# Feed-forward openings reordered, down-phase weight loads issued by ScalarE, the last pair's sums spread over the down phase

### What is the reference?

```python
def rmsnorm(x, g):
    y = x * lax.rsqrt(jnp.mean(x * x, axis=-1, keepdims=True) + EPS)
    return y * g

def sq_relu_mlp(xn, w1, w2):                 # w1 1024 x 4096, w2 4096 x 1024
    h = jax.nn.relu(jnp.einsum('btd,df->btf', xn, w1))
    return jnp.einsum('btf,fd->btd', h * h, w2)

# per layer:  x = x + mixer(rmsnorm(x));  x = x + sq_relu_mlp(rmsnorm(x), w1, w2)
```

### What does the change do?

In the openings of both feed-forward parts, `low_of` of products 0 to 3 moves from GpSimd to VectorE, as do the sums of squares; the first pair's weight sums (`weigh`) move from VectorE to GpSimd and earlier. In the first layer their raw weights get a place and a load of their own. The third and fourth sums are made earlier, and product 6's parts are made after the up phase has begun. The norm is reduced in two parts of 1024 and 64 columns instead of two halves. The tiles of the parts get other places (`SIDES`). In the down phase, the loads of the weight units and of hidden block 0 are issued by ScalarE instead of SyncE; the last pair's `combine`, its high and low parts and its late stores move behind groups of the down phase.

The diff, cut to its core; `stage_recurrent`, ahead of the second feed-forward part, is changed in the same way as `stage_out_projection`, with `weigh` at its tile 5:

```diff
@@ -2514,8 +2521,13 @@
                 d.load_x(sp, i)
             for i in range(2, XPARTS):
                 d.load_x(sp, i)
-            for u in range(4, KD + 2):
+            for u in range(4, KD):
                 d.load(sp, u, u % 2, u)
+                if u == 4:
+                    for t, at in enumerate((AT_RAW0, AT_RAW1)):
+                        sp.dma_start(d.view(at, KD * P), a["w_units"][U_MLP[0] + t]).then_inc(d.first_in[t], 16)
+            for t in range(2):
+                d.load(sp, U_MLP[0] + 2 + t, t, KD + t)
 
         @block.gpsimd
         def _(pool):
@@ -2531,22 +2543,10 @@
             for n in range(KD):
                 if n + 2 < KD:
                     d.split_low(pool, HOME_OUT, n + 2, n % 2)
-                if 1 <= n < KD - 1:
-                    d.sum_up(pool, n, 0)
-                if n == KD - 2:
-                    for i in range(3):
-                        mlp.weight_low(pool, 0, i)
-                for i in ((1, 2) if n % 2 else (0,)):
-                    mlp.low_of(pool, i, n // 2)
-                if n == KD - 2:
-                    for i in (3, 4):
-                        mlp.weight_low(pool, 0, i)
-            for kp in range(KP):
-                mlp.low_of(pool, 3, kp)
-            for i in (5, 6):
-                mlp.weight_low(pool, 0, i)
-            for kp in range(KP):
-                mlp.low_of(pool, 6, kp)
+                for x in ((), (0, 1), (2, 3))[n] if n < 3 else ():
+                    mlp.weigh(pool, 0, x)
+                for i in {4: (0, 1), 5: (2,), 6: (3, 4), 7: (5, 6)}.get(n, ()):
+                    mlp.weight_low(pool, 0, i)
 
         @block.scalar
         def _(act):
@@ -2563,10 +2563,12 @@
                 nc.scalar.activation(d.out_row(k, 0)[:, 0:TS], psf[:, TS * k:TS * (k + 1)], ACT.Copy).then_inc(own_high, 1)
             act.wait_ge(d.par_in, 16)
             for n in range(KD):
+                if n == 4:
+                    for i in range(3):
+                        mlp.weight_high(act, 0, i)
                 if n == KD - 1:
-                    for i in range(5):
-                        if i == 3:
-                            act.wait_ge(d.made, n)
+                    act.wait_ge(d.made, n)
+                    for i in (3, 4):
                         mlp.weight_high(act, 0, i)
                     act.wait_ge(last_read, 2)
                     for kp in range(KP - 1):
@@ -2577,15 +2579,13 @@
                 act.wait_ge(d.taken[n % 2], n // 2 + 1)
                 if n % 2 == 0:
                     mlp.first_rows(act, n // 2)
-                d.square(act, n, 0)
                 for i in ((2, 3) if n % 2 else (1,)):
                     mlp.high_of(act, i, n // 2)
+                d.square(act, n, 0)
             mlp.high_of_row(act, 4, KP - 1)
             mlp.high_of_row(act, 5, KP - 1)
             for i in (5, 6):
                 mlp.weight_high(act, 0, i)
-            for kp in range(KP):
-                mlp.high_of(act, 6, kp)
 
         @block.tensor
...
@@ -2668,27 +2668,35 @@
                 if n == 0:
                     d.split_high(dve, HOME_OUT, 0, 1, 1)
                 if n == KD - 1:
-                    for x in range(4):
-                        mlp.weigh(dve, 0, x)
-                    for i in (4, 5):
-                        for kp in range(KP - 1):
-                            mlp.low_of_row(dve, i, kp)
+                    dve.wait_ge(last_read, 1)
+                    mlp.fourth(dve, KP - 2)
+                    mlp.low_of(dve, 3, KP - 2)
+                    dve.wait_ge(last_read, 3)
+                    for kp in range(KP - 1):
+                        mlp.low_of_row(dve, 4, kp)
                 dve.wait_ge(d.made, n + 1)
                 nc.vector.tensor_tensor(d.x[:, n, :, :], d.x[:, n, :, :], ps[n % 2][:, :, 0:CH], ALU.add
                                         ).then_inc(d.taken[n % 2], 1)
                 if 0 < n < KD - 2:
                     d.split_high(dve, HOME_OUT, n % 2, (n + 2) // 2, n + 1)
                 dve.wait_ge(d.taken[n % 2], n // 2 + 1)
+                kp = n // 2
                 if n % 2 == 0:
-                    mlp.first(dve, n // 2)
+                    mlp.first(dve, kp)
+                    mlp.low_of(dve, 0, kp)
                 else:
-                    mlp.second(dve, n // 2)
-                    mlp.third(dve, n // 2)
+                    mlp.second(dve, kp)
+                    mlp.third(dve, kp)
+                    mlp.low_of(dve, 1, kp)
+                    mlp.low_of(dve, 2, kp)
+                    if kp != KP - 2:
+                        mlp.fourth(dve, kp)
+                        mlp.low_of(dve, 3, kp)
+                if n:
+                    d.sum_up(dve, n, 0)
+            mlp.low_of_row(dve, 4, KP - 1)
             for kp in range(KP):
-                mlp.fourth(dve, kp)
-            d.sum_up(dve, KD - 1, 0)
-            for i in (4, 5):
-                mlp.low_of_row(dve, i, KP - 1)
+                mlp.low_of_row(dve, 5, kp)
         return mlp
 
 
...
                 load_even(n + 2)
-            if n == UPS - 1:
-                for i in range(NPROD):
-                    if i < NPROD - 1 or not layer:
-                        sp.wait_ge(m.up_made, NPROD * n + i // 2 + 1)
-                        load_hidden(0, i)
             early_stores(n)
         sp.wait_ge(m.up_made, NPROD * UPS)
-        if layer:
-            load_hidden(0, NPROD - 1)
-        late_stores(UPS - 1)
         for i in range(NPROD):
-            load_hidden(1, i)
-        for g in range(DOWNS):
-            sp.wait_ge(m.part_low, 4 * g + 4)
-            load(m.first_unit + 2 * UPS + g + 2, g % 2)
-            b = g // KP
-            if g % KP == KP - 1 and b + 2 < NBLK:
-                for i in range(NPROD):
-                    sp.wait_ge(m.part_made, NPROD * g + i + 1)
-                    load_hidden(b + 2, i)
+            load_hidden(sp, 1, i)
+        for b in range(NBLK - 2):
+            for i in range(NPROD):
+                sp.wait_ge(m.part_made, NPROD * (KP * b + KP - 1) + i + 1)
+                load_hidden(sp, b + 2, i)
...
@@ -3058,14 +3068,13 @@
         m.low_of_parts(pool, 0, 3)
         for r in (3, 4):
             m.hidden_low(pool, 0, r)
-        for x in range(2):
-            combined_low(UPS - 1, x)
-
         for g in range(DOWNS):
             b, k = g // KP, g % KP
             if g < DOWNS - 1:
                 for x in range(2):
                     m.low_of_parts(pool, g + 1, x)
+            if g in (2, 3):
+                combined_low(UPS - 1, g - 2)
             if b < LAST:
                 for r in ((), (0,), (1, 2), (3, 4))[k]:
...
@@ -3127,8 +3141,14 @@
                 m.weight_high(act, n, 6)
                 combined_high(n - 1, 1)
             copy(n, 0)
+            if n == 0:
+                for kp in range(KP):
+                    m.high_of(act, 6, kp)
             if more:
                 m.weight_high(act, n + 1, 0)
+            else:
+                for i in range(2):
+                    load_hidden(act, 0, i)
             copy(n, 1)
             if n == 0:
                 root(0)
@@ -3136,19 +3156,28 @@
                 m.weight_high(act, n + 1, 1)
                 m.weight_high(act, n + 1, 2)
             else:
-                m.high_of_parts(act, 0, 0)
-                m.high_of_parts(act, 0, 1)
-                m.hidden_high(act, 0, 0)
-            if n == 0:
-                root(1)
+                for i in range(2, 4):
+                    load_hidden(act, 0, i)
+                for x in range(2):
+                    m.high_of_parts(act, 0, x)
+                act.wait_ge(m.up_made, NPROD * n + 3)
+                for i in range(4, 6):
+                    load_hidden(act, 0, i)
             copy(n, 2)
             if more:
                 m.weight_high(act, n + 1, 3)
+            else:
+                load_hidden(act, 0, 6)
+            if n == 0:
+                m.weight_high(act, 1, 4)
+                root(1)
             relu(n, 0)
             relu(n, 1)
             square(n, 0)
-            if more:
+            if more and n:
                 m.weight_high(act, n + 1, 4)
+            elif n:
+                m.hidden_high(act, 0, 0)
             square(n, 1)
             relu(n, 2)
             if more:
@@ -3156,14 +3185,13 @@
             else:
                 m.hidden_high(act, 0, 1)
             square(n, 2)
-        relu(UPS - 1, 3)
-        combined_high(UPS - 1, 0)
-        square(UPS - 1, 3)
         m.high_of_parts(act, 0, 2)
         m.high_of_parts(act, 0, 3)
-        for r in range(2, 5):
+        relu(UPS - 1, 3)
+        m.hidden_high(act, 0, 2)
+        square(UPS - 1, 3)
+        for r in (3, 4):
             m.hidden_high(act, 0, r)
-        combined_high(UPS - 1, 1)
 
         def next_rows(k):
             for o in (2 * k, 2 * k + 1):
@@ -3175,7 +3203,7 @@
                 d.square(act, o, 1)
 
         def unit_high(slot):
```

(125 more changed lines are left out.)

133 lines of the change are left out of this document (63 added, 70 removed).

### What does the profiler show before the change?

The page is one execution under the profiler, slowest core; times in us unless marked ns, Lnnn a source line. Parts: engine busy times, 40 slices in busy tenths (PEclk is TensorE's granted clock), DMA queues, the critical chain, the costliest instruction groups (busy, mean ns, idle before and its releaser), DMA issues.

```text
span 2632.6 us, 46713 instructions
## 1 busy us (share of the span) xinstructions
PE 2457.1 (93%) x17446; PEld 2276.8 (86%) x17446; DVE 1775.4 (67%) x2942; ACT 1256.9 (48%) x2318; POOL 1419.6 (54%) x948
## 2 busy tenths in 40 slices
PE   7999999989878899996999989998979999799999
PEld 6668788856668899996999989997969999799999
DVE  5368775446557777776787776656477777577877
ACT  5348884866434455553333343345345555333322
POOL 4114550027348666655777773233666666577775
PEclk9989999989888999998999999999989999999999
DMA  5402332635451455555535312133124555635352
GB/s 150 139 21 74 98 92 92 216 86 151 144 198 40 133 166 177 179 176 208 209 119 208 125 33 90 69 127 127 43 77 166 170 182 176 241 137 210 131 196 101
DMA packets 171515, 360.57 MB, mean 137 GB/s; under 512 B 29621, under 2 KB 69685, under 8 KB 171013
## 3 DMA queue, kind: packets, MB, share of 16 engines
q1 hardware_dynamic: 166810, 352.31, 39.4%
q10 hardware_dynamic: 4480, 5.27, 0.6%
HBM read 251.19 MB, written 127.38 MB: 144 GB/s over the span
## 4 chain that ended last, share of the span: by engine, by line
PE 59%; DVE 4%; POOL 3%; issue 2%; DMA 2%; ACT 2%; SPq 1%; DVEq 0%; ACTq 0%; POOLq 0%
PE d_ps L3282 24%; PE d_ps L3234 23%; PE d_ps L2404 11%; DMA unit_raw<-w_units 1%; PE d_ps L3634 1%; POOL row_parts L2801 1%; POOL plain_tail L2431 1%; POOL row_parts L2937 1%; DVE row_parts L2770 1%; DMA row_parts<-hidden_parts 0%; SPq L2965 0%; SPq L2986 0%; DVE row_parts L3762 0%; DVE weight_rows L2837 0%; POOL plain_tail L3041 0%
## 5 line engine op out<-in xcount | busy, mean ns | idle before, releaser
L3282 PE MATMUL d_ps<-row_parts,weight_parts 128*128 128x272 f32 x5376 | 686.8, 291 | 40.0 <-DVE x_t L3390 29.7
L3234 PE MATMUL d_ps<-row_parts,weight_parts 128*128 128x272 f32 x5376 | 686.0, 291 | 40.2 <-POOL row_parts L2801 22.9
L3282 PEld LDWEIGHTS d_ps<-row_parts,weight_parts 128*128 128x128 f32 x5376 | 683.8, 191 | 42.9 <-issue 38.0
L3234 PEld LDWEIGHTS d_ps<-row_parts,weight_parts 128*128 128x128 f32 x5376 | 683.7, 191 | 42.1 <-issue 32.7
L3390 DVE TENSOR_TENSOR x_t<-x_t,d_ps 128x544 f32<-128x544 f32 (+1 forms) x512 | 394.6, 786 | 131.0 <-PE d_ps L3282 125.8
L2404 PE MATMUL d_ps<-row_parts,weight_parts 128*128 128x364 f32 (+1 forms) x1944 | 338.7, 335 | 28.6 <-DVE row_parts L2626 12.0
L2404 PEld LDWEIGHTS d_ps<-row_parts,weight_parts 128*128 128x128 f32 x1944 | 330.1, 191 | 34.3 <-issue 19.6
L2856 POOL TENSOR_TENSOR weight_parts<-unit_raw,weight_parts 128x512 fp32r<-128x512 f32 x128 | 169.9, 1328 | 235.2 <-ACT weight_parts L2852 235.2
L2922 ACT ACTIVATE weight_parts<-unit_raw 128x512 fp32r<-128x512 f32 x128 | 80.2, 627 | 410.3 <-DVE unit_raw L2902 393.4
L2926 POOL TENSOR_TENSOR weight_parts<-unit_raw,weight_parts 128x512 fp32r<-128x512 f32 x128 | 176.5, 1379 | 158.8 <-ACT weight_parts L2922 155.0
L2937 POOL TENSOR_TENSOR row_parts<-row_parts 128x1088 fp32r<-128x1088 f32 x80 | 203.3, 2558 | 22.0 <-ACT row_parts L2932 21.9
(11 more groups left out here) (400 smaller groups left out, 3997.4 us busy)
## 6 DMA issues: line engine op xcount, KB each, us to landing
unit_raw<-w_units SPq DMA_DIRECT2D x160, 512.0 KB, 4.2
row_parts<-hidden_parts SPq DMA_DIRECT2D x144, 544.0 KB, 8.3
hidden_parts<-plain_tail SPq DMA_DIRECT2D x224, 272.0 KB, 4.8
hidden_parts<-own_rows SPq DMA_DIRECT2D x64, 272.0 KB, 4.8
unit_raw<-w_in SPq DMA_DIRECT2D x48, 256.0 KB, 2.8
proj_rows<-rows SPq DMA_DIRECT2D x32, 256.0 KB, 2.0
s_win<-win_cache SPq DMA_DIRECT2D x2, 3968.0 KB
proj_rows<-rows SPq DMA_DIRECT2D x36, 128.0 KB, 1.8
```

The lines of the kernel that those rows point to most:

```text
L3234: last = nc.tensor.matmul(out[:, c, :], m.ring(i, e)[:, P * kp:P * (kp + 1)], m.side(i, f, kp)[:, HC * c:HC * (c + 1)], start=(i in (0, 1, ...
L3282: last = nc.tensor.matmul(out[:, c, :], m.part_slot(g, i, e)[:, P * q:P * (q + 1)], m.hidden_row(b, i, f)[:, at:at + HC], start=(i in (0, ...
```

### How long did it take before?

| | before |
|---|---|
| median of three runs | 2631.69 us (2629.42 to 2631.89) |
| the profiled execution | 2634.41 us |
| its span | 2632.6 us |
| TensorE busy | 2457.1 us, 93% |
| VectorE busy | 1775.4 us, 67% |
| ScalarE busy | 1256.9 us, 48% |
| GpSimd busy | 1419.6 us, 54% |
| mean granted TensorE clock | 0.966 |

### What was expected?

TensorE was taken to bound the kernel; 15 us and 20 us from the two layers' up openings plus 28 us from the down openings made 63 us, so 2569 us, 8 times in 10 between 2552 and 2600 us.

### Faster or slower?

The edit saved 1.1% of the run time.

| | before | after |
|---|---|---|
| median | 2631.79 us (2629.42 to 2637.0, four runs) | 2600.75 us (2597.36 to 2610.02, four runs) |
| the profiled execution | 2634.41 us | 2603.81 us |
| its span | 2632.6 us | 2601.9 us |
| TensorE busy | 2457.1 us | 2455.2 us |

The kernel became faster: the ratio is 0.9885, with a 95% interval of 0.9853 to 0.9916. That is 31 us, where 63 us were forecast, and the time lies just outside the range.

A forecast was written before the change was run, and what follows sets the result against it.

The forecast's parts named there:

- the up openings: First pair of each up phase: 5 us idle left of 18 and 23; with the clock 15 and 20 us back.
- The places: Nearly all feed-forward idle time, about 40 us per line, lies at each up phase's first pair and down phase's first groups.
- The down openings: First groups of each down phase: 7 us idle left of 19 to 20; with the clock 14 us back per layer.
- The clock: Products after a gap run slowly, 24 matmuls in 4.93 against 3.36 us; gains counted in both up and down openings.
- The way to the other side: ScalarE's waits delay high parts 0.6 us in all 64 down groups; openings gain 30 us; 2640 us; slower over 0.2%: 0.05.

### Why was the prediction wrong, and where it was right?

**Main cause of the outcome.** The kernel gained 31 us. With the up openings changed and the down phase as before it took 2621.99 us against 2633.09 us, so the up openings bring about 9.5 us by the ratio of 0.9964, and the down phase the other two thirds, about 21 us. The down phase gains because two gaps per layer disappear from TensorE's first two down groups. One, of 9.1 and 8.5 us, was VectorE's wait for the third group's weights, whose load stood in SyncE's queue behind the stores of GpSimd's last low parts and nine hidden loads. The other, of 5.5 us in each layer, was VectorE combining the last up pair. A new gap of 8.4 and 8.6 us in front of the first down product takes part of this back.

**The places** were forecast right. The four openings held about 78 of the 80 us of idle time that the two feed-forward phases had, and it is there that time was won.

**The down openings** were forecast at 28 us, with 7 us of idle time left for each layer. The idle time fell by 17.5 us and the busy time by 5.9 us; the granted clock of the first down opening, from 1190 to 1240 us, rose from 0.83 to 0.90 of full speed. That is 23.4 us by the profile. 10.6 and 10.8 us of idle time were left. Three things differ from the forecast.

- It named the queue and the earlier sums together. With the weight loads alone put back into SyncE's queue the kernel took 2606.81 us, with the last pair's sums and stores alone put back 2607.85 us; the 9 us gap came back in neither. One of the two was enough for that gap.
- It said that the last pair's combining leaves VectorE. It stayed on VectorE and moved behind the first four groups' additions; with it put back ahead of the down groups, waits of 3.2 and 1.7 us for VectorE came back in the first layer.
- It left the remaining wait to transfers sharing bandwidth. They do cause it, but through the stores and at another place: a new gap of 8.4 and 8.6 us in front of the first down product. The hidden block's nine loads of 544 KB, moved to ScalarE's queue, run beside SyncE's stores, which then land after 10.5 us instead of 4.2 us. The low part's store takes 12.6 us, and ScalarE stands 10.3 us in front of a copy that waits for it. With these loads alone put back into SyncE's queue, behind the earlier stores, the kernel took 2591.08 us, a ratio of 0.9839 (0.9812 to 0.9865) against 0.9885 (0.9853 to 0.9916). So this one piece of the change costs about 10 us, of which 7.1 us stand in the down products' idle time; the two intervals overlap by a little. The Trainium skill, in "DMA: Bandwidth & Descriptors", section "Queues, rings and completion order", says that each DMA engine takes turns between the queue rows it has work for, packet by packet. By that rule a second queue takes its share from the first, and the trace agrees: the stores land after 10.5 us beside the second queue's loads and after 4.2 us without them.

**The up openings** were forecast at 35 us with the clock. This is the step that failed: "I leave 5 us of idle time per opening". The waits add up to 15.4 us in the first layer and 11.9 us in the second, where the kernel before had 17.6 and 22.7 us. So 13 us of idle time were won where 31 us were counted. The sum took VectorE's operations between its last addition and the last opening row as about nine short ones, covered by three products of TensorE, with nothing late before them. The trace has twelve, which end 14.5 us behind it, and shows three things. By the profile the up openings gave back 12 us (13 us of idle time, less 0.8 us more busy time) instead of 35 us.

- VectorE comes late to its last addition: it starts at 835.2 us, when TensorE had gone on from that tile at 828.2 us. TensorE's first wait, 7.55 us, ends with low parts that are made right behind this addition. Sums of squares, the earlier tiles' fourth sums and lows stand ahead of it, much of it GpSimd's work before. The kernel before was nearly as late (837.6 us), so only 2 us were won there in the first layer.
- VectorE's last five lows take 8.92 us, 1.78 us each. With GpSimd kept idle during them they took 3.56 us, or 0.71 us each. The Trainium skill, in "SBUF — State Buffer", section "SBUF: two separate sides", states that VectorE and GpSimd share a port pair: when VectorE's operation has two inputs in SBUF and GpSimd's reads SBUF, whichever starts first holds the pair for the whole instruction and the other waits. The five lows have two such inputs, and the trace agrees: 1.78 us beside GpSimd, 0.71 us without.
- Behind the lows come the next pair's weight sums, the mean of the norm and a reciprocal of 6.54 us. Keeping GpSimd idle cut the first layer's wait for the mean from 5.39 to 0.69 us and yet left the time at 2601.04 us, because the wait moved to the gather behind the reciprocal, and in the second layer to a later weight load. VectorE's order still bounds these openings; a version with a shorter list was not tried.

**The clock** was to give back some microseconds at each opening. It did so in the down phase (busy 686.8 to 680.9 us) and not in the up phase (686.0 to 686.8 us): in the first layer's opening the granted clock was 0.77 both before (828 to 865 us) and after (838 to 870 us). In the second layer's it rose from 0.69 (1902 to 1941 us) to 0.83 (1890 to 1930 us), and yet the busy time of that up phase did not fall (341.6 to 342.9 us). The first 48 matmuls behind a gap take 7.9 to 9.0 us after the change, where 24 took 4.8 to 5.6 us behind a gap and 3.36 us without one before.

**The way to the other side,** ScalarE stalling in all 64 down groups, did not happen: behind the openings the down products have 1.1 us of idle time in all. ScalarE did stall for a transfer, but once per layer, in the last up pair.

**What stays open.** The groups of feed-forward and projection products became 35.4 us shorter by the page, the profiled span 30.7 us, so 4.7 us were lost elsewhere in that execution. About 3 us of these are TensorE's waits before the norm's small matmuls, which grew from 0.8 to 3.9 us. The rest, under 2 us, was not traced, and is less than what repeated runs differ by: the changed kernel's own four spread over 12.7 us.

### What carries over to other kernels?

When work moves to another engine, add up that engine's whole list up to the operation that TensorE waits for, at the durations it has beside the other engine, and look at how late it already is. Moving the hidden loads to a second queue added no bandwidth here: at their busiest around this turn the transfers moved 430 GB/s with two queues and 437 GB/s with the hidden loads in one. Ask which stores a moved load will run beside, and who waits for those. When two repairs reach the same wait, test each alone before giving either the credit.

### What did the runs show of the hardware?

- VectorE's operations of 128 by 544 with two inputs in SBUF take 0.71 us alone and 1.78 us while GpSimd runs its own, as five of them took 3.56 and 8.92 us; GpSimd's 128 by 512 operations go from about 1.28 to 1.77 us in the same stretches.
- VectorE's reciprocal of 128 by 1024 takes 6.54 us, while the reading of the mean from PSUM, of the same size, takes 1.22 us. Everything in VectorE's list behind it waits: the gather that TensorE needed started only when it ended.
- A 272 KB store lands 4.2 us after its issue (median of eight, six of them issued ahead of the hidden loads in the same queue), and 10.5 us when those loads come from the other queue at the same time.
